# A two-layer RWKV-7, attention and GLA trunk: the RWKV chunk matrices inverted between the attention heads instead of between the GLA steps

### Which function is being tuned?

```python
def _rwkv7_scan(r, w, k, v, a, b):                       # 4 heads
    def step(state, inp):
        r_t, w_t, k_t, v_t, a_t, b_t = inp
        sa = jnp.einsum('bhvk,bhk->bhv', state, a_t)
        state = (state * w_t[:, :, None, :] + sa[..., None] * b_t[:, :, None, :]
                 + v_t[..., None] * k_t[:, :, None, :])
        return state, jnp.einsum('bhvk,bhk->bhv', state, r_t)

def _gla_chunked(q, k, v, lg):                           # 6 heads, chunks of 64
    b = jnp.cumsum(lg, axis=2)
    b_last = b[:, :, -1]
    q_in, k_in = q * jnp.exp(b), k * jnp.exp(-b)
    k_end = k * jnp.exp(b_last[:, :, None] - b)
    att = jnp.where(causal, jnp.einsum('bnihk,bnjhk->bnhij', q_in, k_in), 0.0)
    o_intra = jnp.einsum('bnhij,bnjhv->bnihv', att, v)
    kv = jnp.einsum('bnjhk,bnjhv->bnhkv', k_end, v)
    def step(state, inp):                                # scan over chunks
        kv_n, decay_n = inp
        return state * decay_n[..., None] + kv_n, state
    return o_intra + jnp.einsum('bnihk,nbhkv->bnihv', q_in, s_before)

def reference(...):
    for layer in range(2):
        u = rms_norm(h, mix_norm_g[layer])
        proj = u @ w_in[layer]
        o_rwkv, v_first = rwkv7_group(y_rwkv, ...)       # decay, gates, scan, group norm, bonus
        o_att = dilated_attention_group(y_att, positions)  # 6 heads, softmax
        o_gla = gla_group(y_gla, ...)                    # gates, chunked scan, norm, silu gate
        h = h + concatenate([o_rwkv, o_att, o_gla]) @ w_out[layer]
        u = rms_norm(h, ffn_norm_g[layer])
        h = h + (swiglu(u, ...) if layer == 0 else moe_swiglu(u, ...))   # dense; top 2 of 8
    return rms_norm(h, final_norm_g)
```

### What does the change do?

The tokens are turned, the first chunk matrices made and the inversion run in steps between heads and projections. The token copies, the matrices and the inverse live in other buffers, all head scores use one PSUM bank, and both groups' X updates share a bank and one addition. The RWKV matrices and solves of the later steps then lie beside GLA's gates, GLA's states follow in one piece, and the last chunks of both recurrences make no state. One output block moves from the recurrence behind the group norm's first sum. The residual is added bank by bank. Layer 0's first weights are loaded, rounded and split in two halves, and the positions come through SyncE's queue.

```diff
+        part(KB * T)
+        tok_v = part(NT * 256, NT)
         lc = sb("lc", [P, RP, NCH])
         tmps = sb("tmps", [P, 3, RP, T])
         tmpA, tmpB, tmpC = (tmps[:, i, :, :] for i in range(3))
 
 
-        MT, X, ML, Y, T1 = (mats[:, i, 0:512].rearrange("p (a b c) -> p a b c", a=2, b=4) for i in range(5))
+        gst = sb("gst", [P, GP, P])
+        gtmp = sb("gtmp", [P, GP, P])
+        tok_a, tok_b, tok_k = sw, aa, tmpC
+
+        def blocks(x):
+
+            return x.rearrange("p (a b c) -> p a b c", a=2, b=4)
+
+        mask_part = nc.alloc_sbuf_tensor_at("mask_part", [P, 512], F32, offset=address["gst"])
+        inverse_t = nc.alloc_sbuf_tensor_at("inverse_t", [P, 512], F32, offset=address["std"])
+        MT, Y, T1 = (blocks(x.rearrange("p a t -> p (a t)")) for x in (tmpA, tmpB, mixT[:, 0:RP, :]))
+        ML, X = blocks(mask_part[:, :]), blocks(inverse_t[:, :])
         rows_of = [slice(q * CH, (q + 1) * CH) for q in range(2)]
         st = sb("st", [P, RP, P])
 
...
+                if j == 0:
+                    sp.dma_start(ring[:, 0, 0:n // 2], src[:, 0:n // 2]).then_inc(S("rows_loaded"), 16)
+                    sp.dma_start(ring[:, 0, n // 2:n], src[:, n // 2:n]).then_inc(S("slot0_loaded"), 16)
+                    return
                 sp.dma_start(ring[:, j % RING, 0:n], src).then_inc(S(f"slot{j % RING}_loaded"), 16)
...
                 for q, src in enumerate((At, Bt, Kt, ym)):
                     if q < 3:
                         pe.wait_ge(S("scan_inputs"), 4 * l + q + 1)
                     else:
                         pe.wait_ge(S("v_ready"), l + 1)
                     if q == 0:
-                        pe.wait_ge(S("sw_ready"), l + 1)
+                        pe.wait_ge(S("kk_floor"), l + 1)
+                    elif q == 1:
                         pe.wait_ge(S("bonus_ready"), l + 1)
-                    if q == 2:
-                        pe.wait_ge(S("gg_ready"), l + 1)
-                    if q == 3 and l == 1:
-                        pe.wait_ge(S("v_gate"), 1)
+                    else:
+                        pe.wait_ge(S("tok_taken"), 4 * l + q - 1)
                     for t in range(NT):
                         for p in range(RP):
                             x = src[:, p, t * P:(t + 1) * P] if q < 3 else ym[:, 4 + p, t * P:(t + 1) * P]
-                            last = nc.tensor.transpose(bank[2 + q][:, t * T + p * P:t * T + (p + 1) * P], x, ident)
...
                     pe.wait_ge(S("y0_ready"), 2 * l + g + 1)
-                    pe.wait_ge(S("tok_taken"), 4 * l + 4)
                     for m in range(4):
                         for r in rows_of:
-                            last = mm(bank[4 + g][r, m * CH:(m + 1) * CH], T1[r, g, m, :], C("eye", CH)[r, :],
-                                      start=True, stop=True)
-                    last.then_inc(S("m0_done"), 1)
+                            last = mm(bank[5][r, g * T + m * CH:g * T + (m + 1) * CH], T1[r, g, m, :],
+                                      C("eye", CH)[r, :], start=True, stop=True)
+                last.then_inc(S("m0_done"), 1)
 
             def invert_product(l, lev):
...
                     pe.wait_ge(S("u_chunk"), l * NCH + n + 1)
-                    for p in range(RP):
-                        cc = slice(p * P, (p + 1) * P)
-                        mm(bank[4][:, cc], tokm[rows, 1, t, cc], uu[rows, t, cc], start=True, stop=False)
-                        last = mm(bank[4][:, cc], tokm[rows, 2, t, cc], tokm[rows, 3, t, cc], start=False, stop=True)
-                    last.then_inc(S("ds_done"), 1)
-                    out_block(l, n)
+                    if n < NCH - 1:
+                        for p in range(RP):
+                            cc = slice(p * P, (p + 1) * P)
+                            mm(bank[4][:, cc], tok_b[rows, t, cc], uu[rows, t, cc], start=True, stop=False)
+                            last = mm(bank[4][:, cc], tok_k[rows, t, cc], tok_v[rows, t, cc], start=False, stop=True)
+                        last.then_inc(S("ds_done"), 1)
+                        out_block(l, n)
                 pe.wait_ge(S("pair_taken"), l * 8 + 8)
...
                 head_sum("ro_taken", l + 1, "mean_done", 2, flat(tmpC))
+                out_block(l, 3)
+                head_sum("cen_ready", l + 1, "var_done", 3, flat(tmpB))
                 out_block(l, 4)
-                head_sum("cen_ready", l + 1, "var_done", 3, flat(tmpB))
                 out_block(l, 5)
 
...
                     mm(bank[p // 2][:, (p % 2) * T + n * CH:(p % 2) * T + (n + 1) * CH], gst[:, p, :],
                        gqk[:, p, n * CH:(n + 1) * CH], start=(n == 0 and p != 1), stop=False,
                        skip_group_check=True)
-                for p in range(GP):
+                for p in range(GP if n < NCH - 1 else 0):
                     cc = slice(p * P, (p + 1) * P)
                     last = mm(bank[6][:, cc], ktok[rows, t, cc], gv[rows, t, cc], start=True, stop=True)
-                last.then_inc(S("gds_done"), 1)
+                if n < NCH - 1:
+                    last.then_inc(S("gds_done"), 1)
 
             def gla_inside(l):
...
                               stop=(i == KB - 1), skip_group_check=True)
-                if i == 7:
+                    if i == 7 and m % 2:
+                        last.then_inc(S("wout_used"), 1)
+                if i in (2, 5):
                     last.then_inc(S("wout_used"), 1)
 
...
+                        last.then_inc(S("last_down"), 1)
                 last.then_inc(S("down_done"), 1)
 
...
+            hold(12, cols=P)
             for l in range(2):
                 norm(2 * l)
...
                 scores(l, 0)
+                rwkv_products(l)
                 scores(l, 1)
-                for h in range(5):
-                    project(l, 12 + h)
-                    turn_probs(l, h)
-                    if h < 4:
-                        scores(l, h + 2)
-                    else:
-                        pe.wait_ge(S("kk_floor"), l + 1)
-                        hold(3, 2)
-                    attend(l, h)
+                project(l, 12)
+                pe.wait_ge(S("tok_taken"), 4 * l + 4)
+                pairwise(l, 0, None, Bt, At)
+                turn_probs(l, 0)
+                scores(l, 2)
+                attend(l, 0)
+                level0(l)
+
+                project(l, 13)
+                invert_product(l, 1)
+                turn_probs(l, 1)
+                scores(l, 3)
+                invert_update(l, 1)
+                attend(l, 1)
+
+                invert_product(l, 2)
+                project(l, 14)
+                invert_update(l, 2)
+                turn_probs(l, 2)
+                scores(l, 4)
+                invert_product(l, 3)
+                attend(l, 2)
+
+                invert_update(l, 3)
+                project(l, 15)
+                invert_product(l, 4)
+                turn_probs(l, 3)
+                scores(l, 5)
+                invert_update(l, 4)
+                attend(l, 3)
+
+                invert_product(l, 5)
+                project(l, 16)
+                turn_probs(l, 4)
+                attend(l, 4)
+                invert_update(l, 5)
                 turn_probs(l, 5)
                 gla_gates(l)
-                rwkv_products(l)
-                pe.wait_ge(S("pt_taken"), 6 * l + 6)
-                hold(7)
-                pe.wait_ge(S("tok_taken"), 4 * l + 2)
-                pairwise(l, 0, None, Bt, At)
                 attend(l, 5)
-                level0(l)
-
-                invert_product(l, 1)
-                invert_update(l, 1)
-                hold(4)
-                invert_product(l, 2)
-                invert_update(l, 2)
-                invert_product(l, 3)
-                hold(7)
-                gla_token_major(l)
-                invert_update(l, 3)
-                invert_product(l, 4)
-                gla_pairwise(l)
-                invert_update(l, 4)
-                invert_product(l, 5)
-                gla_scan(l, 0)
-                invert_update(l, 5)
-                gla_scan(l, 1)
+
                 pe.wait_ge(S("y_updated"), l * 10 + 10)
                 pairwise(l, 1, None, Kt, At)
-                gla_scan(l, 2)
                 rwkv_solve_nv(l)
-                gla_scan(l, 3)
                 pe.wait_ge(S("scan_inputs"), 4 * l + 4)
                 pairwise(l, 2, None, Bt, ym)
-                gla_inside(l)
                 pairwise(l, 3, None, Kt, ym)
                 rwkv_solve_c(l)
+                hold(14)
+                gla_token_major(l)
+                hold(4, 1, T)
+                gla_pairwise(l)
+                for n in range(NCH):
+                    gla_scan(l, n)
+                gla_inside(l)
                 gla_norm(l)
                 rwkv_scan(l)
...
+                    a(flat(x), bank[2 + q % 2][:, :], ACT.Copy).then_inc(S("tok_taken"), 1)
                 exponentials(0)
                 exponentials(1)
```

(218 more changed lines are left out.)

120 lines of the change are left out of this document (47 added, 73 removed).

### What did one profiled run look like?

The page is one execution under the profiler, slowest core; times in us unless marked ns, Lnnn a source line. Parts: engine busy times, 40 slices in busy tenths (PEclk is TensorE's granted clock), DMA queues, the critical chain, the costliest instruction groups (busy, mean ns, idle before and its releaser), DMA issues.

```text
span 1655.4 us, 31740 instructions
## 1 busy us (share of the span) xinstructions
PE 1624.3 (98%) x13002; PEld 1466.4 (89%) x13002; DVE 1255.4 (76%) x1809; ACT 1020.4 (62%) x1606; POOL 21.6 (1%) x25
## 2 busy tenths in 40 slices
PE   7999999999999999999999999999999999999997
PEld 7789889999977988998999989998999999998996
DVE  6745565554663656988979998979998979998996
ACT  5534343443544345777777777777777777777775
POOL 0002000000000200000000000000000000000000
PEclk9999999999999999999999999999999999999999
DMA  7430135444433015999999999999999999999992
GB/s 273 154 107 36 39 115 191 176 174 183 166 116 140 3 44 222 356 372 364 345 340 355 357 363 357 354 330 361 363 363 363 350 335 356 355 360 361 351 363 93
DMA packets 40967, 430.65 MB, mean 260 GB/s; under 512 B 4944, under 2 KB 5072, under 8 KB 6016
## 3 DMA queue, kind: packets, MB, share of 16 engines
q1 hardware_dynamic: 40784, 428.59, 69.2%
q0 software_dynamic: 48, 0.13, 0.1%
HBM read 427.66 MB, written 1.05 MB: 259 GB/s over the span
## 4 chain that ended last, share of the span: by engine, by line
PE 94%; DVE 3%; ACT 1%; DMA 1%; issue 0%; DVEq 0%; SPq 0%; ACTq 0%
PE bank L1060 38%; PE bank L1074 19%; PE bank L914 7%; PE bank L508 5%; PE bank L941 4%; PE bank L497 3%; PE bank L846 2%; PE bank L1129 1%; PE bank L474 1%; PE bank L1111 1%; PE bank L854 1%; PE bank L1040 1%; PE bank L528 1%; PE bank L468 1%; PE bank L614 1%; DVE ring_low L1712 1%
## 5 line engine op out<-in xcount | busy, mean ns | idle before, releaser
L1060 PE MATMUL bank<-w_high,x_low 128*96 128x256 f32 x1792 | 502.1, 280 | 0.0
L1060 PE MATMUL bank<-w_high,x_high 128*96 128x256 f32 x1792 | 501.2, 280 | 0.5 <-ACT x_high L1590 0.5
L2154 DVE TENSOR_TENSOR ring_low<-ring,w_high 128x1024 fp32r<-128x1024 f32 x256 | 301.3, 1218 | 26.2 <-ACT w_high L1565 25.4
L1060 PEld LDWEIGHTS bank<-w_high,x_high 128*96 128x96 f32 x1792 | 290.4, 162 | 16.3 <-issue 0.6
L1060 PEld LDWEIGHTS bank<-w_high,x_low 128*96 128x96 f32 x1792 | 290.1, 162 | 0.0
L1060 PE MATMUL bank<-ring_low,x_high 128*96 128x256 f32 x1024 | 287.7, 281 | 0.0
L1565 ACT ACTIVATE w_high<-ring 128x1024 fp32r<-128x1024 f32 x256 | 256.2, 1054 | 0.0
L2154 DVE TENSOR_TENSOR lent_low<-lent,w_high 128x1024 fp32r<-128x1024 f32 x192 | 225.6, 1214 | 9.1 <-ACT w_high L1565 9.1
L1060 PE MATMUL bank<-lent_low,x_high 128*96 128x256 f32 x768 | 215.7, 281 | 0.0
L1565 ACT ACTIVATE w_high<-lent 128x1024 fp32r<-128x1024 f32 x192 | 192.4, 1056 | 0.0
L1060 PEld LDWEIGHTS bank<-ring_low,x_high 128*96 128x96 f32 x1024 | 165.7, 162 | 8.7
(11 more groups left out here) (347 smaller groups left out, 3138.5 us busy)
## 6 DMA issues: line engine op xcount, KB each, us to landing
ring<-in_moe SPq DMA_DIRECT2D x128, 1536.0 KB, 8.6
lent<-in_moe SPq DMA_DIRECT2D x96, 1536.0 KB, 8.7
ring<-in_ffn SPq DMA_DIRECT2D x22, 1536.0 KB, 6.5
ring<-in_w_in SPq DMA_DIRECT2D x18, 1536.0 KB, 6.2
ring<-in_w_out SPq DMA_DIRECT2D x4, 1536.0 KB, 6.3
ring<-in_w_out SPq DMA_DIRECT2D x2, 1024.0 KB, 4.8
ring<-in_w_in SPq DMA_DIRECT2D x2, 576.0 KB, 3.6
cst<-in_const SPq DMA_DIRECT2D x1, 1136.5 KB, 14.8
```

Of the source, the lines that this page charges most:

```text
L1060: last = mm(bank[4 + par][0:CAP, 0:2 * P], x_parts[e // 2 % 2][x][:, 4 * q + k, e % 2, :], w[y], start=(q + k + x + y == 0), stop=(q == 1 ...
L2154: tt(half(low_slot(c % MRING), q), half(slot(c % MRING), q), w_high[:, c % 2, q, :], ALU.subtract).then_inc(S("low_ready"), 1)
```

### What were the times without the change?

| | us |
|---|---|
| median of 3 runs | 1658.08 (1655.34 to 1659.06) |
| profiled execution, its own time | 1657.54 |
| its span | 1655.4 |
| PE busy | 1624.3 (98%) |
| DVE busy | 1255.4 (76%) |
| ACT busy | 1020.4 (62%) |
| DMA, mean | 260 GB/s |
| layer 0, last projection's last matmul starts | 122.09 |
| layer 0, first matmul of the recurrence starts | 174.19 |

### Faster or slower?

Slower: a run takes 1.2% more time than it did.

The changed kernel took 1677.97 us (1676.07 to 1678.64), against 1658.51 us for the kernel before in the same comparison: a ratio of 1.0118, interval 1.0105 to 1.0131, so 19.5 us slower. Its profiled span is 1676.7 us, against 1655.4 us.

What follows compares the result with a forecast made beforehand. TensorE was taken to bound the changed part; each layer gains about 7 us and pays about 14, losing some 7. Over the kernel, 14 lost less 5 gained outside made about 9 us slower: 1666 us, range 1649 to 1679.

Steps and rivals of the forecast that it cites:

- TensorE bounds this part, and a wait that loses its cover is paid in full: Layer 0, last projection to recurrence: TensorE only 1.6 us idle, so reordering can only remove filler or work.
- New waits, less the filler taken out and plus the filler put in: the reordering alone: Per layer: about 14 us of new waits; 30 filler matmuls out, some 6 us net; 18 in, 4.4 us.
- The single waits: GLA's piece: 3.3 us behind the gate chain, 1.2 at the masked copy before the states, 1.9 before gla_norm.
- the three later state steps: GLA's three state updates, 1.9 us each with handoffs, over 2.1 us of filler: 3.6 us of wait.
- the token copies: In the heads, token copies queue behind two roundings, about 2 us, within 3 to 5 us of waits there.
- The edges: Savings apart from the new order: last states, output-block wait, residual by banks, halved first load.
- The last states: Last state products of GLA and RWKV removed: 0.9 and 1.1 us saved per layer.
- the group norm's wait: Before the last output blocks, one more block covers the group norm: 1.6 us saved per layer.
- the residuals: Residual added bank by bank removes most of the 1.45 us in front of each norm, three times.
- The start: Start of the kernel: halving the first load saves one or two us.
- The clock is open either way: Layer 1 averaged 0.87 over 40 us, some 5 us; denser heads may win it back, an idler tail double it.
- The way it named to the other side: Projections cover the waits in the heads and layer 1 keeps full clock: about 1651 us; chance of faster 0.27.

### Why the direction was right and the size was not

The main cause of the 19.5 us: the reordering moves the chunk inversion away from GLA and leaves GLA's gates, states and norm as one chain between TensorE and the other engines with little other work beside it. TensorE waits there some 7.5 us per layer (2.40 + 1.22 + 0.26 + 1.84 + 1.73), and the granted clock falls from 1.00 to 0.50 for about 24 us in layer 0 and over 30 us in layer 1. That is paid twice. With filler matmuls in only those waits the kernel took 1660.51 us instead of 1677.97 us: the low clock costs 17.5 us. The reordering itself costs about as much again, 20.6 us with its waits filled, and the 18.0 us that the rest of the change gains pay for only one of the two.

The Trainium skill describes the pattern in "TensorE: Matmul & The Clock Gate", section "HAM oscillation — how this bites in real kernels", for matmuls that wait on DMA: the wait between two bursts of matmuls puts the clock back to its lower level, and the next burst starts slow. The traces agree for the changed kernel, here with waits of at most 2.40 us on VectorE and ScalarE: the products that make GLA's states went from 0.99 us to 1.65 us behind the waits, and took 0.93 us where these were filled. It is not the whole story, as the kernel before fell to 0.50 in layer 1 (575 to 585 us) without a wait above 0.15 us in the 90 us before. What exactly lets the clock fall stays open.

The balance from the runs: the edges alone (early filler, first load in halves, no last states, moved output block, residual by banks, in the old order) gain 18.0 us (1639.91 against 1657.89 us); the reordering with its waits filled costs 20.6 us (1660.51 against 1639.91 us); the low clock costs 17.5 us. The sum is +20.1 us; the direct measurement is +19.5 us. Between the two profiled executions filling the waits was worth 19.8 us of span (1676.7 against 1656.9 us); the medians differ by less, and half of the filled kernel's executions had a somewhat lower mean clock (0.994 to 0.996, against 0.998 or 0.999).

Point by point:

- *TensorE bounds this part, and a wait that loses its cover is paid in full.* Right, and too mild: a wait is also paid in the work behind it.
- *New waits, less the filler taken out and plus the filler put in: the reordering alone.* By the forecast's terms (14 us of new waits, less 6 us of filler and 1.6 us of old idle time, plus 4.4 us of new filler) it came to 10.8 us per layer. With the clock kept at 1.00, the stretch from first scores to recurrence took 95.5 us against 85.5 us: 10.0 us. The single waits: 2.40 us where 3.3 was forecast, 1.22 for 1.2, 1.73 for 1.9; before the three later state steps 0.26 and 1.84 us for 3.6, the slowed work hiding the rest (17 filler matmuls, by an estimate of 0.24 us each 4.1 us, fit in there at full clock); in the heads and solves 2.8 us in all for 3 to 5, of them 1.28 at the token copies for about 2. One count was wrong and did no harm: the change takes out 25 filler matmuls per layer and not 30, which at 1.73 us for seven are 6.2 us, near the 6 us of the sum.
- *The edges.* By the forecast's terms they were worth about 12 us (3.6 us per layer and 5 us outside); alone they gained 18.0 us. The last states, the group norm's wait and the residuals were read about rightly (2.6 us in layer 0's recurrence, no 1.62 and 1.45 us waits left). The start was sized at one or two microseconds and gave 3.8: behind the early filler the first norm's matmuls took 3.72 us instead of 6.18 us, which the forecast had not counted. Some 2.7 us more came in layer 1, where the kernel with the edges alone kept its clock for longer. This error went the other way and hid some 6 us of the clock's.
- *The clock is open either way.* This is the step that failed. The forecast called the clock open and put it at zero in the sum, beside a loss of some 5 us in the kernel before that might double. That loss measured 2.7 us, and the new one 17.5 us. The sum of 9 us and the forecast of 1666 us lack it; the measured 1677.97 us is 12 us above them and only just inside the range of 1649 to 1679 us. The evidence was there: layer 1 before already averaged 0.87 over 40 us with TensorE 39.88 us busy of 40, so there was no margin, and the forecast itself added 14 us of waits to each such stretch. The way it named to the other side, waits in the heads covered by the projections, held in part (1.28 us at the token copies and 0.74 us in two more), but layer 1 did not keep its clock.

### What carries over to other kernels?

Where a stretch of small dependent matmuls holds full clock only thanks to filler, price a new wait twice: its own length, and the slower work behind it until the clock comes back. Before moving work out of such a stretch, see which chains it was covering; what looks like tidy grouping (one recurrence in one piece) takes the cover from each of its steps. Filling the new waits with matmuls whose results nobody reads, sized to end when the wait does, is a cheap way to measure which part of a loss is clock.

### What did the runs show that was not expected?

- Leaving filler out can make a kernel slower: in the kernel with the edges alone, 64 filler matmuls fewer gave 1651.81 us instead of 1639.91 us. In the stretch from first scores to recurrence of layer 0 the time went from 85.5 us to 91.6 us (84.21 to 175.82 us).
- In the changed kernel, filling the first two of GLA's waits (3.6 us of 7.5 us per layer) saved 4.5 us, filling all of them 17.5 us: with the state steps' wait of 0.97 us left in place the clock fell right behind it, in both layers. In the edges kernel without filler the low clock stayed through a window where the records show TensorE 9.88 us busy of 10.
- At the start the profile's granted clock reads 1.00 while the first norm's matmuls took up to 0.765 us each, against 0.379 us later. With twelve filler matmuls during the wait for the input the same 16 records took 3.72 us instead of 6.18 us; no run has this filler without the other changes at the start.
